# Expert weights laid out in runs of eight rows per partition, with gate and up products in two passes over the contraction

## The diff under test

The loads of gate and up give partition p the rows 8p to 8p + 7 of an expert's matrix, which lie next to each other in memory; the first piece is rows 0 to 3 of each such run (8 KB per partition and matrix), the second is rows 4 to 7. Before, a piece was half of the columns of all rows, in runs of 1 KB. The down matrix comes in one piece instead of two. The transposes of the gathered rows pick every eighth column, so that the columns match this order. The gate and up products go over the first half of the contraction for all four column blocks, then over the second half, and hold four PSUM banks meanwhile.

```diff
+        xg_k = xg.rearrange("p h (m k) -> p h k m", k=KD)
...
-        w_loaded = [sem(f"w_loaded{i}") for i in range(4)]
+        w_loaded = [sem(f"w_loaded{i}") for i in range(3)]
+        low_used = sem("low_used")
...
-                wgd = a["w_gate"].rearrange("e (k p) f -> e p k f", p=P)
-                wud = a["w_up"].rearrange("e (k p) f -> e p k f", p=P)
+                wgd = a["w_gate"].rearrange("e (p k) f -> e p (k f)", p=P)
+                wud = a["w_up"].rearrange("e (p k) f -> e p (k f)", p=P)
                 wdd = a["w_down"].rearrange("e (f p) d -> e p f d", p=P)
-
-                def at(x, lo, hi):
-                    return x[bass.ds(e, 1)].rearrange("a p k f -> p (a k) f")[:, :, lo:hi]
-
                 if piece < 2:
-                    lo, hi = DE // 2 * piece, DE // 2 * (piece + 1)
-                    sp.dma_start(wg_e[:, :, lo:hi], at(wgd, lo, hi)).then_inc(w_loaded[piece], 16)
-                    sp.dma_start(wu_e[:, :, lo:hi], at(wud, lo, hi)).then_inc(w_loaded[piece], 16)
+                    r = slice(KD // 2 * DE * piece, KD // 2 * DE * (piece + 1))
+                    for dst, src in ((wg_e, wgd), (wu_e, wud)):
+                        sp.dma_start(dst.rearrange("p k f -> p (k f)")[:, r],
+                                     src[bass.ds(e, 1)].rearrange("a p n -> p (a n)")[:, r]).then_inc(w_loaded[piece], 16)
                 else:
-                    lo, hi = ((0, D - 2 * P), (D - 2 * P, D))[piece - 2]
-                    sp.dma_start(wd_e[:, :, lo:hi], at(wdd, lo, hi)).then_inc(w_loaded[piece], 16)
-
-            for piece in range(4):
+                    sp.dma_start(wd_e, wdd[bass.ds(e, 1)].rearrange("a p f d -> p (a f) d")).then_inc(w_loaded[2], 16)
+
+            for piece in range(3):
                 weights(0, piece)
...
-                for piece, job in enumerate(("gu1", "gu3", "y2", "y3")):
-
-                    wait_full(sp, "chunk", q - 1, job)
-                    weights(e, piece)
+                sp.wait_ge(low_used, q)
+                weights(e, 0)
+                wait_full(sp, "chunk", q - 1, f"gu{KE - 1}")
+                weights(e, 1)
+                wait_full(sp, "chunk", q - 1, f"y{KD // 2 - 1}")
+                weights(e, 2)
...
-                            mm = pe.transpose(bank[:, at:at + n], xg[0:n, h, (2 * j + k) * P:(2 * j + k + 1) * P],
+                            mm = pe.transpose(bank[:, at:at + n], xg_k[0:n, h, 2 * j + k, :],
                                               ident[0:n, 0:n])
...
-                for f in range(KE):
-                    bank = wait_free(pe, "chunk", q, f"gu{f}")
-                    if f % 2 == 0:
-                        pe.wait_ge(w_loaded[f // 2], 32 * q + 32)
-                    for m, w in enumerate((wg_e, wu_e)):
-                        for k in range(KD):
-                            mm = pe.matmul(bank[:, m * CH:m * CH + size], w[:, k, f * P:(f + 1) * P],
-                                           xTm[:, k, :, 0:size // 2],
-                                           start=(k == 0), stop=(k == KD - 1))
-                    mm.then_inc(full("chunk", f"gu{f}"), 1)
+                for half in range(2):
+                    pe.wait_ge(w_loaded[half], 32 * q + 32)
+                    for f in range(KE):
+                        bank = wait_free(pe, "chunk", q, f"gu{f}") if half == 0 else ps[JOBS.bank("chunk", f"gu{f}")]
+                        for m, w in enumerate((wg_e, wu_e)):
+                            for k in range(KD // 2 * half, KD // 2 * (half + 1)):
+                                mm = pe.matmul(bank[:, m * CH:m * CH + size], w[:, k, f * P:(f + 1) * P],
+                                               xTm[:, k, :, 0:size // 2],
+                                               start=(m == 0 and k == 0), stop=(m == 1 and k == KD - 1))
+                        if half == 1:
+                            mm.then_inc(full("chunk", f"gu{f}"), 1)
+                    if half == 0:
+                        mm.then_inc(low_used, 1)
...
-                    if j == 0 or j == 3:
-                        pe.wait_ge(w_loaded[2 + j // 3], 16 * q + 16)
+                    if j == 0:
+                        pe.wait_ge(w_loaded[2], 16 * q + 16)
```

## What the kernel has to compute

```python
def expert_ffn(xb, wg, wu, wd):
    return (jax.nn.silu(xb @ wg) * (xb @ wu)) @ wd

# hier_moe: each token goes to its top 2 of the 8 experts in one group of 4; per expert:
yb = lax.map(lambda a: expert_ffn(a[0], w_gate[a[1]], w_up[a[1]], w_down[a[1]]), (xb, blk_expert))
...
y = jax.ops.segment_sum(y_sorted.astype(jnp.float32) * g_sorted[:, None], tok_sorted, num_segments=N)
```

## Where the time went without the edit

| | |
|---|---|
| median of 3 runs | 1784.66 us (1784.59 to 1786.18) |
| profiled execution, span | 1787.2 us |
| TensorE matmul busy | 1678.6 us, 94% of the span |
| TensorE weight load busy | 1434.2 us, 80% |
| VectorE, ScalarE, GpSimd busy | 603.5, 365.8, 348.5 us |
| DMA in the whole span | 322.25 MB, 221004 packets, of which 173274 under 2 KB |
| first chunk's gate and up begins | 875.8 us |
| 1400 to 1600 us | TensorE busy 200.00 us, granted clock 1.00, DMA share 1.06, 318 GB/s |

### Profiler output for the unedited kernel

The page is one execution under the profiler, slowest core; times in us unless marked ns, Lnnn a source line. Parts: engine busy times, 40 slices in busy tenths (PEclk is TensorE's granted clock), DMA queues, the critical chain, the costliest instruction groups (busy, mean ns, idle before and its releaser), DMA issues.

```text
span 1787.2 us, 28410 instructions
## 1 busy us (share of the span) xinstructions
PE 1678.6 (94%) x10624; PEld 1434.2 (80%) x10624; DVE 603.5 (34%) x1770; ACT 365.8 (20%) x768; POOL 348.5 (19%) x535
## 2 busy tenths in 40 slices
PE   6999999999999999997599999999999999999960
PEld 4768676767676676765499999999999999999950
DVE  3536363545464554644311111111111111111114
ACT  2313131413132131322011111111111111111113
POOL 1101111111111010101112222222222222222235
PEclk9999999999999999998699999999999999999985
DMA  9410202011010101026288899999999999999968
GB/s 298 184 71 1 83 12 82 12 59 35 35 59 35 59 12 71 1 60 172 59 243 247 266 271 279 278 276 292 301 300 297 322 314 312 322 323 322 314 185 349
DMA packets 221004, 322.25 MB, mean 180 GB/s; under 512 B 24889, under 2 KB 173274, under 8 KB 220970
## 3 DMA queue, kind: packets, MB, share of 16 engines
q1 hardware_dynamic: 200538, 264.07, 44.6%
q0 software_dynamic: 17984, 48.81, 12.9%
q10 hardware_dynamic: 2448, 8.91, 1.2%
HBM read 268.97 MB, written 52.78 MB: 180 GB/s over the span
## 4 chain that ended last, share of the span: by engine, by line
PE 92%; DMA 2%; DVE 2%; POOL 1%; issue 1%; ACT 1%; SPq 0%; ACTq 0%; POOLq 0%; DVEq 0%
PE ps L834 28%; PE ps L696 18%; PE ps L847 14%; PE ps L757 13%; PE ps L719 7%; PE ps L856 3%; PE ps L818 2%; PE ps L779 2%; PE ps L729 2%; PE ps L683 1%; PE ps L771 1%; DMA w_in_sb<-acc_rows 1%; PE ps L742 1%; DMA out_y<-w_in_sb 0%; DMA acc_rows<-w_in_sb,idx_out 0%
## 5 line engine op out<-in xcount | busy, mean ns | idle before, releaser
L834 PE MATMUL ps<-w_out_sb,w_in_sb 128*128 128x128 f32 (+4 forms) x4096 | 510.2, 285 | 1.2 <-ACT w_out_sb L973 1.2
L834 PEld LDWEIGHTS ps<-w_out_sb,w_in_sb 128*128 128x128 f32 x4096 | 506.6, 190 | 1.5 <-issue 1.5
L696 PE MATMUL ps<-hT,w_in_sb 128*128 128x256 f32 (+1 forms) x1728 | 360.5, 369 | 3.2 <-issue 3.2
L696 PEld LDWEIGHTS ps<-hT,w_in_sb 128*128 128x128 f32 x1728 | 313.6, 191 | 46.4 <-issue 7.4
L847 PE MATMUL ps<-w_out_sb,w_in_sb 128*128 128x128 f32 (+4 forms) x2048 | 259.0, 287 | 0.0
L847 PEld LDWEIGHTS ps<-w_out_sb,w_in_sb 128*128 128x128 f32 x2048 | 252.5, 190 | 0.3
L757 PE MATMUL ps<-w_out_sb,catT 128*128 128x512 f32 x544 | 237.9, 598 | 4.8 <-DVE catT L1167 4.8
L334 POOL TENSOR_TENSOR pad<-mhalf 128x1 f32<-128x1 f32 x149 | 36.4, 245 | 1041.3 <-ACT h2T L882 240.3
L757 PEld LDWEIGHTS ps<-w_out_sb,catT 128*128 128x128 f32 x544 | 103.7, 192 | 132.6 <-issue 127.5
L1320 DVE TENSOR_TENSOR w_out_sb<-ps,w_out_sb 128x128 f32<-128x128 f32 (+4 forms) x128 | 39.4, 307 | 471.6 <-ACT w_out_sb L979 471.6
L1324 DVE COPY w_out_sb<-ps 128x256 f32<-128x256 f32 (+4 forms) x128 | 58.4, 456 | 224.0 <-PE ps L847 224.0
(11 more groups left out here) (184 smaller groups left out, 1266.4 us busy)
## 6 DMA issues: line engine op xcount, KB each, us to landing
w_in_sb<-in_w_gate SPq DMA_DIRECT2D x64, 1024.0 KB, 6.5
w_in_sb<-in_w_up SPq DMA_DIRECT2D x64, 1024.0 KB, 9.6
w_in_sb<-in_w_down SPq DMA_DIRECT2D x32, 1536.0 KB, 9.7
w_in_sb<-in_w_down SPq DMA_DIRECT2D x32, 512.0 KB, 10.4
xa<-in_x SPq DMA_DIRECT2D x17, 512.0 KB, 3.9
xr<-in_x SPq DMA_DIRECT2D x17, 512.0 KB, 3.4
acc_rows<-xr SPq DMA_DIRECT2D x17, 512.0 KB, 2.6
w_in_sb<-acc_rows SPq DMA_DIRECT2D x17, 512.0 KB, 8.2
```

What stands on the lines that cost most here:

```text
L696: mm = pe.matmul(bank[:, cc * n:(cc + 1) * n], w_in_v[:, k, col:col + P], hT[:, k, 0:n], start=(k == 0), stop=(k == KD - 1))
L834: mm = pe.matmul(bank[:, m * CH:m * CH + size], w[:, k, f * P:(f + 1) * P], xTm[:, k, :, 0:size // 2], start=(k == 0), stop=(k == KD - 1))
```

## Forecast, written ahead of the run

TensorE was taken to bound the expert stage; longer weight runs, two passes and later down weights counted 0, strided transposes 16 us: 1784.7 + 16 = 1801 us, between 1783 and 1816, chances 0.10 faster, 0.30 same, 0.60 slower.

## Measured

New time over old: 1.0106, so slower.

The kernel after takes 1804.13 us (median of 4 runs, 1803.52 to 1804.73), the kernel before 1785.42 us in the same session: ratio 1.0106, 95% interval 1.0094 to 1.0119. It is slower by 18.7 us, or 1.1%.

A forecast was written before the change was run, and what follows sets the result against it.

The forecast's parts named there:

- TensorE bounds the expert stage, so that quicker weights are worth nothing: Expert stage: weight traffic hides behind the matmuls, so longer runs that shorten the landings are worth about 0.
- two passes over the contraction cost nothing: Gate and up: two passes hold the same 128 matmuls per chunk with the same columns, so 0.
- The price of the strided load: Transposes of gathered rows: 40 ns more each, 0.65 us a chunk, 21 us at most, of which 16 us was taken.
- the discount: Strided transposes over 32 chunks: only 16 us taken of the 21 us at most.
- the ceiling: Strided transposes: 0.65 us a chunk over 32 chunks, 21 us at most.
- The reason behind the price: Strided weight load of the transposes: the skill's note on a penalty per new 16-byte line was cited, unshown by any run.
- The rival: Transposes: moving columns set the pace, the stride is free, quicker weights shorten the first wait; about 1780 us, faster 0.10.
- quicker weights would shorten the 5.5 us wait for the first gathered rows: Before the first chunk, part of the rival: quicker weights shorten this wait, so the time falls to about 1780 us.
- long runs might hold up the gathers and scatters on GpSimd: Smaller risk on the slow side: GpSimd's loop over scatter and gather of rows becomes longer than a chunk; no size given.

## Looking back

### Why the kernel became slower, and which steps of the prediction held

The main cause is the strided weight load. Since expert rows are dealt to partitions eight by eight, the transposes of the gathered rows take every eighth column as TensorE weights, and 16 of them then take 1.88 us instead of 1.16 (66 columns moving), in a stage where TensorE has no gap to hide it in. With adjacent columns put back in the transposes alone, and the long runs and two passes kept, the kernel took 1784.99 us against 1785.4 us before the change; with the stride alone put into the kernel before, it took 1804.58 us, against 1804.13 us for the full change.

**That TensorE bounds the expert stage, so that quicker weights are worth nothing: right.** The change cut the packets from 221004 to 89420 and the DMA share of 1400 to 1600 us from 1.06 to 0.91, and TensorE was busy 200.00 of those 200 us in both kernels. With all of the change but the stride, the DMA share was 0.93 and the ratio to the kernel before 0.9999 (0.9989 to 1.0009): long runs, two passes and one down piece together move the time by at most 2 us. The landings fell little, as from 6.5 to 5.9 us for gate, and in both kernels TensorE waits for none of them.

**That two passes over the contraction cost nothing: right.** Gate and up take 14.46 us for a chunk of 128 columns in one pass and in two.

**The price of the strided load: right in mechanism and near in size.** The prediction put the strided transpose at the pace of a full 128-column matmul, 113 ns instead of 72, which made 0.65 us a chunk and 21 us at most, and took 16 us of that without giving a reason for the discount. By the same reading (the duration of a group of 16, divided by 16) it measured 117 ns. From the start of one chunk to the start of the next, TensorE took 24.31 us before and 24.96 us after at 128 columns, which is the 0.65 us of the prediction; it took 0.62 us more at 132 and 140 columns, 0.60 at 156 and 0.51 at 180. There are 9, 5, 7, 8 and 3 chunks of these sizes: 9 x 0.65 + 12 x 0.62 + 8 x 0.60 + 3 x 0.51 = 19.6 us. So the ceiling was nearly right, and the discount was most of the 2.7 us by which 16 fell short of the measured 18.7.

In the two profiled executions 4.9 us go the other way. The first chunk's gate and up started 2.8 us earlier after the change: 1.2 us of it were gained before the first gather started, where the kernels do the same work, and 1.6 us in the wait for the gathered rows. This gate and up then took 1.4 us less, and the stage after the last chunk 0.7 us less. 19.6 - 4.9 = 14.7 us, which is the difference of the spans. The 1.4 us come from the granted clock: TensorE had been busy for only 5.9 and 8.0 of the 27 us up to 872 us (before and after), the clock stood at 0.50 then, and it came back to 1.00 sooner after the start of this product in the kernel after. First the kernel before: the first chunk's gate and up (start, duration, line L834), and TensorE in the stretch around its start (its length, busy time, granted clock, DMA share, GB/s):

```profile
875.83 22.69 PE ps L834 x128
872.00:885.00 13.00, 11.75 (x57) 0.62 0.22 57
```

then the kernel after:

```profile
873.02 21.27 PE ps L834 x128
872.00:885.00 13.00, 11.98 (x69) 0.84 0.23 57
```

Whether these small terms belong to the kernels or to the two executions is not shown, and the times speak for the executions. The profiled execution before, with its 1787.2 us, is longer than each of the 13 timed ones of that kernel (spans of 1780.6 to 1785.0 us), and the medians differ by 18.7 us, near the 19.6 us of the chunks alone.

**The reason behind the price was open, and the one that seemed to fit does not.** The Trainium skill, page "SBUF — State Buffer", in the note on cachelines under "Door 1: The DMA port swizzle", gives 16-byte cachelines, asks for at least two hits in each for full bandwidth, and says that each access that crosses to a new one pays a penalty; for float32 it gives 4 elements as how far one can stride for free. By that rule a stride of 8 should cost, and a stride of 2, with two hits in each line, little or nothing; a stride of 4 has one hit in a line, but is still within the free distance that is given. Measured, 16 transposes took 1.88 us at a stride of 8, 2.04 us at 4, 2.03 us at 2, and 1.16 us adjacent. That a stride of 8 costs agrees, the steps do not: all three strides that were tried lose the pace of adjacent reading. Nor is it the place of the first element in its line: within a group the transposes start at columns 0 to 7 in turn, two at each, and at a stride of 8 those of columns 1 to 7 follow one another at 110 to 114 ns on average, whatever their offset. What in the weight load sets the price stays open.

**The rival, that moving columns set the pace of the pair and hide the stride: wrong in the chunks, and right in one place.** Taken record by record, from the third of a group on, the starts of the adjacent transposes lie 62, 67 and 77 ns apart with 66, 78 and 90 columns moving at full clock, so that their pace goes with the moving columns. Those of the strided ones lie 111 ns apart in all three cases: up to 90 moving columns, the strided load sets the pace. The chain of waits shows where the rival holds, in the very first transposes (90 columns moving), which run at a granted clock of 0.50 (the 1.2 GHz level) after the gaps of the plan (start, duration; L818 is the transposes). First the kernel before:

```profile
871.91 2.68 PE ps L818 x16
```

then the kernel after:

```profile
869.16 2.68 PE ps L818 x16
```

There the starts lie 150 ns apart in both, about twice the 77 ns of full clock, and the strided load costs nothing. So its pace does not simply follow TensorE's clock: at twice the cycle time, 111 ns would have become 222.

**That quicker weights would shorten the 5.5 us wait for the first gathered rows: a shorter wait was seen, but quicker weights are not the reason.** It was 3.9 us with the whole change, 5.6 us with all of it but the stride, 4.0 us with the stride alone and the weights in runs of 1 KB, and 3.8 and 3.9 us with strides of 4 and 2. So it is short in the four strided kernels and long in the two others. But each figure is of a single execution, and nothing strided has run when the gather lands. The execution with 5.6 us is the second longest of ten of its kernel, and the one with 5.5 us is longer than all timed ones of its own. Whether the wait goes with the stride or with long executions is not shown; it is worth 1.6 us.

**That long runs might hold up the gathers and scatters on GpSimd: did not happen.** TensorE's only wait for gathered rows in the expert stage is that first one, and GpSimd was busy 52 of the 200 us from 1400 on, against 53 before.

### What to carry to other kernels

Where TensorE has no gap, a cheaper transfer buys nothing, and a layout chosen for it may have to be paid for on the other side: look at which matmul or transpose now reads its stationary operand with a step. Before dealing rows in runs, price a transpose with few moving columns, since there the weight load sets the pace; behind a slow matmul the same stride was free (150 ns apart at half clock), and behind a wide one it may be. If the long runs are wanted, the permutation would have to go to a place that is off the critical path; no run tried that, and the long runs gained nothing measurable here.

### What the runs showed of the hardware

With float32 weight loads of 128 columns at full clock, transposes follow one another every 62 ns when the elements are adjacent (66 columns moving), every 111 ns at a stride of 8 elements and every 120 ns at strides of 2 and 4. The start of a group pays nothing: the second transpose starts 61 ns after the first at a stride of 8 as well as with adjacent elements. The Trainium skill, page "TensorE: Matmul & The Clock Gate", section "LDWEIGHTS (loading the stationary operand)", puts a load at its columns divided by 1.2 in ns, which is 107 ns for 128 columns; the strided loads come near that with 111 and 120 ns, and the adjacent ones run faster than it, with 62 ns.

That the smaller strides cost more than the larger one was not expected. It shows in the kernels' times, too: 1809.84 us at 4 and 1809.70 us at 2, against 1804.13 us at 8. No run tells why.
